# The embedding's gate as a sigmoid, its residual add on GpSimd

**Trace summary.** How to read it: one execution, slowest core, us unless ns; L and a number is a source line. 1 busy time by engine, 2 the same in 40 slices (tenths; PEclk the granted TensorE clock), 3 DMA queues, 4 the chain that set the end, 5 groups by cost and what they waited for, 6 DMA issues and landing times.

```text
span 3487.9 us, 50253 instructions; the slowest of 8 cores (3451.7 to 3487.9 us)
## 1 busy us (share of the span) xinstructions
PE 2799.6 (80%) x14538; PEld 1271.6 (36%) x14538; DVE 2099.9 (60%) x3609; ACT 1493.1 (43%) x3340; POOL 625.5 (18%) x616
## 2 busy tenths in 40 slices
PE   4777879987788889965777778989877777879895
PEld 1333434433333334422333333344333333334342
DVE  4555565666555557665656546476665655465666
ACT  3444355234454363233454534621445454346223
POOL 1222210012222200011223222000212322210001
PEclk9888999998898999986898989999988898989998
DMA  4231234331322334333453352443224442333331
GB/s 96 53 59 26 53 72 79 68 67 26 61 49 40 75 61 73 61 59 116 118 129 108 91 120 50 79 81 69 57 76 109 124 103 88 90 79 67 75 61 62
DMA packets 84057, 264.19 MB, mean 76 GB/s; under 512 B 8784, under 2 KB 14928, under 8 KB 67408
## 3 DMA queue, kind: packets, MB, share of 16 engines
q0 software_dynamic: 26368, 159.43, 25.3%
q1 hardware_dynamic: 57424, 101.56, 9.2%
HBM read 371.80 MB, written 48.56 MB: 121 GB/s over the span
## 4 chain that ended last, share of the span: by engine, by line
PE 45%; DVE 21%; issue 17%; ACT 10%; DMA 5%; SPq 1%; DVEq 1%; POOL 1%; ACTq 0%; POOLq 0%
PE pR L797 11%; PE pR L722 9%; PE pR L617 7%; PE pR L786 7%; DVE hn L1095 4%; PE pR L589 3%; DVE C L1273 2%; ACT Sf L957 2%; DVE ssm L1229 2%; ACT og L976 2%; PE pR L578 2%; DMA SQ<-lnraw 2%; DVE SQ L1086 2%; DMA hT<-xT 2%; DMA ss_out<-ssm 1%
## 5 line engine op out<-in xcount | busy, mean ns | idle before, releaser
L617 PE MATMUL pR<-w,hn 128*128 128x512 bf16 (+1 forms) x2176 | 610.6, 434 | 81.9 <-DVE ssm L1229 66.0
L722 PE MATMUL pR<-gT,w 128*128 128x512 bf16 x2048 | 483.5, 394 | 17.6 <-DVE ssm L1229 13.7
L797 PE MATMUL pR<-hn,w 128*128 128x512 bf16 x2048 | 470.0, 384 | 28.9 <-DVE C L1360 28.8
L617 PEld LDWEIGHTS pR<-w,hn 128*128 128x128 bf16 (+1 forms) x2176 | 223.3, 107 | 367.5 <-issue 208.8
L856 ACT ACTIVATE SQ<-hT 128x512 f32<-128x512 f32 (+1 forms) x288 | 180.8, 632 | 399.1 <-DVE hT L1258 207.7
L589 PE MATMUL pR<-hn,w 128*128 128x512 bf16 x1024 | 280.1, 421 | 37.4 <-DVE ssm L1229 27.1
L722 PEld LDWEIGHTS pR<-gT,w 128*128 128x128 bf16 x2048 | 202.0, 101 | 264.1 <-issue 55.5
L797 PEld LDWEIGHTS pR<-hn,w 128*128 128x128 bf16 x2048 | 197.2, 99 | 257.7 <-issue 43.7
L1258 DVE TENSOR_TENSOR hT<-hT,pR 128x512 f32<-128x512 f32 x256 | 172.3, 682 | 155.9 <-PE pR L722 155.8
L1442 POOL TENSOR_TENSOR SQ<-SQ 128x512 f32<-128x512 f32 (+1 forms) x108 | 150.7, 1395 | 634.6 <-ACT SQ L856 632.2
L748 PE MATMUL pR<-hn,w 128*128 128x512 bf16 x1024 | 259.7, 399 | 0.0
(11 more groups left out here) (179 smaller groups left out, 4329.9 us busy)
## 6 DMA issues: line engine op xcount, KB each, us to landing
w<-WAVZ POOLq DMA_DIRECT2D x32, 1024.0 KB, 8.7
w<-WO POOLq DMA_DIRECT2D x32, 1024.0 KB, 8.5
w<-WBUZ POOLq DMA_DIRECT2D x32, 1024.0 KB, 8.0
ssm<-st_in SPq DMA_DIRECT2D x128, 256.0 KB, 2.8
ss_out<-ssm SPq DMA_DIRECT2D x128, 256.0 KB, 3.1
w<-WAQF POOLq DMA_DIRECT2D x32, 512.0 KB, 5.5
w<-WG POOLq DMA_DIRECT2D x16, 1024.0 KB, 8.1
w<-WBV POOLq DMA_DIRECT2D x16, 1024.0 KB, 11.5
```

The source lines that it names most:

```text
L617: ins = mm(pp[0:M, :], lhsT=hn[:, kt, lt * 128:lt * 128 + M], rhs=w[:, kt, :], start=(kt == 0), stop=(kt == 7))
L722: ins = mm(pp[:, :], lhsT=w[:, a, (m % 4) * 128:(m % 4 + 1) * 128], rhs=gT[:, 8 * g + a, 512 * b:512 * b + 512], start=(a == 0), stop=(a = ...
L797: ins = mm(pp[:, :], lhsT=w[:, kt, off:off + 128], rhs=hn[:, kt, 512 * b:512 * b + 512], start=(kt == 0), stop=(kt == 7))
```

**Old kernel.**

- time, median of 3 runs: 3679.05 us (3493.32 to 3724.0)
- the profiled execution: time, span: 3488.9 us, 3487.9 us (slowest core; the cores 3451.7 to 3487.9)
- granted TensorE clock, by core: 0.907 to 0.914
- PE busy: 2799.6 us, 80%
- VectorE (DVE) busy: 2099.9 us, 60%, 3609 instructions
- ScalarE (ACT) busy: 1493.1 us, 43%
- GpSimd (POOL) busy: 625.5 us, 18%, 616 instructions
- chain that ended last: PE 45%, DVE 21%, issue 17%, ACT 10%, DMA 5%

**Computes.**

```python
for i in range(DEPTH):                       # 4 layers: HGRN2 mixer (even), gated MLP (odd)
    hn = rmsnorm(h, norm_mix[i])
    y = mixer_i(hn)                          # ends in a projection 2048 -> 1024
    h = h + y
    gate = jax.nn.sigmoid(rmsnorm(h, norm_ple[i]) @ w_ple_gate[i])   # 1024 -> 1024
    h = h + gate * (p[i] @ w_ple_proj[i])                            # 256 -> 1024
return rmsnorm(h, norm_final)
```

**Patch.** ScalarE computes the gate with its sigmoid function in place of tanh of half the argument. VectorE multiplies gate and projection, in one pass. The add to the residual is an instruction of GpSimd, which waits for VectorE's product, for the add before it and for the mixer's add to the same tile. The first ScalarE pass of the next mixer that reuses `TG` waits for the last of these adds.

```diff
--- before.py
+++ after.py
@@ -1017,7 +1017,7 @@
                 k = PLE[(st,) + a]
                 act.wait_ge(s_r, R[key])
                 act.wait_ge(s_h, k - 2)
-                fn(out=TG[k % 2][:, 0:n], in_=ring[slot(key)][:, 0:n], func=AF.Tanh, scale=0.5).then_inc(s_e[slot(key)], 1)
+                fn(out=TG[k % 2][:, 0:n], in_=ring[slot(key)][:, 0:n], func=AF.Sigmoid).then_inc(s_e[slot(key)], 1)
 
             def ple(*a):
                 gate("ple", a, 512)
@@ -1031,7 +1031,7 @@
                 M = 128 if lt < 8 else 16
                 t = TG[k % 2]
                 act.wait_ge(s_r, R[key])
-                act.wait_ge(s_h, PLE["ple2", i - 1, p] if p == 1 else PLE["ple", i - 1, p, 1, 7])
+                act.wait_ge(s_h, PLE["ple", i - 1, p, 1, 7])
                 act.wait_ge(s_b0, BL[i, p])
                 act.wait_ge(s_vr, k - 2)
                 act.wait_ge(s_g2, k - 1)
@@ -1264,23 +1264,18 @@
                     done(("out2", i, p, 0))
                 tt(out=hT[:, :, 1024:1040], in0=hT[:, :, 1024:1040], in1=ring[slot(key)][:, 0:128].rearrange("p (m s) -> p m s", s=16), op=ALU.add).then_inc(s_e[slot(key)], 1)
 
-            def gated(st, a, n, h_):
+            def gated(st, a, n):
                 kg, kp = ("g" + st,) + a, ("p" + st,) + a
-                k = PLE[(st,) + a]
-                t = TG[k % 2][:, 0:n]
+                t = TG[PLE[(st,) + a] % 2][:, 0:n]
                 done(kg)
                 dve.wait_ge(s_r, R[kp])
-                stt(out=t, in0=t, scalar=1.0, in1=ring[slot(kp)][:, 0:n], op0=ALU.add, op1=ALU.mult).then_inc(s_e[slot(kp)], 1)
-                done(kp)
-                if st == "ple2":
-                    t = t.rearrange("p (m s) -> p m s", s=16)
-                stt(out=h_, in0=t, scalar=0.5, in1=h_, op0=ALU.mult, op1=ALU.add).then_inc(s_h, 1)
+                tt(out=t, in0=t, in1=ring[slot(kp)][:, 0:n], op=ALU.mult).then_inc(s_e[slot(kp)], 1)
 
             def ple(i, p, b, m):
-                gated("ple", (i, p, b, m), 512, hT[:, m, 512 * b:512 * b + 512])
+                gated("ple", (i, p, b, m), 512)
 
             def ple2(i, p):
-                gated("ple2", (i, p), 128, hT[:, :, 1024:1040])
+                gated("ple2", (i, p), 128)
 
             def bset(i, p, part):
                 j = i // 2
@@ -1451,6 +1446,23 @@
                     pool.wait_ge(s_o, RB[before(c) + (2 * b + 1,)])
                 tt(out=qtil[:, 512 * b:512 * b + 512], in0=X[0][:, :], in1=X[1][:, :], op=ALU.mult).then_inc(s_qt, 1)
 
+            def gated(st, a, t, h_):
+                pool.wait_ge(*read(("p" + st,) + a))
+                pool.wait_ge(s_h, PLE[(st,) + a] - 1)
+                if st == "ple2":
+                    pool.wait_ge(*read(("out2", a[0], a[1], 1)))
+                else:
+                    pool.wait_ge(*read(("out", a[0], a[1], 1) + a[2:]))
+                tt(out=h_, in0=h_, in1=t, op=ALU.add).then_inc(s_h, 1)
+
+            def ple(i, p, b, m):
+                a = (i, p, b, m)
+                gated("ple", a, TG[PLE[("ple",) + a] % 2], hT[:, m, 512 * b:512 * b + 512])
+
+            def ple2(i, p):
+                t = TG[PLE["ple2", i, p] % 2][:, 0:128].rearrange("p (m s) -> p m s", s=16)
+                gated("ple2", (i, p), t, hT[:, :, 1024:1040])
+
             def sprep(i, p, h):
                 c = (i, p, h)
                 pool.wait_ge(*read(("sprep",) + c))
@@ -1494,7 +1506,7 @@
                 tt(out=mr[:, 3, 0:nt], in0=mr[:, 2, 0:nt], in1=half[:, 0:nt], op=ALU.pow).then_inc(s_mp, 1)
 
             pool.wait_ge(s_setup, 4)
-            run(dict(w=w, nsq=nsq, qk=qk, sprep=sprep, tl=tl, tls=tls, bstat=bstat))
+            run(dict(w=w, nsq=nsq, ple=ple, ple2=ple2, qk=qk, sprep=sprep, tl=tl, tls=tls, bstat=bstat))
 
 
         def program_sp():
```

**Outcome.** Change in run time: +0.39%.

Over 20 runs of each kernel the ratio of after to before is **1.0039, with a 95% interval of 1.0026 to 1.0052**: 0.39% slower, 13.6 us of 3490. (The medians of all runs, 3504.14 us after and 3577.47 us before, can't be compared: in part of the runs one half of the chip was disturbed, and the ratio leaves those out.) The forecast was the right side, slower by 1.3%, and its size was too large by a factor of over 3. In the profiled executions the mean span of the eight cores went from 3466.3 to 3486.0 us, that of the slowest core from 3487.9 to 3494.6 us; the granted clock was 0.905 to 0.909 after, 0.907 to 0.914 before.

The account below looks back on a forecast made before the run. TensorE bounds most of the span, but not the embedding stage, where it waits on VectorE and GpSimd. 16 half stages x 3.3 us = 53, of which 48 taken, on 3679.05 give 3727 us, range 3680 to 3780.

Parts of the forecast that it names:

- the stage is not bound by TensorE: Embedding stage: TensorE reaches the next norm's matmul early and waits 4.75 us for VectorE's last square sum.
- the two engines stand in each other's way: Embedding stage: VectorE and GpSimd hardly overlap when both read two SBUF operands; 3.95 us of work took 3.92.
- the tiles ahead of it stay as they are: Embedding half stage, tiles ahead of the stretch from tile 3 to the norm matmul: no change in time.
- the tail: Tile 3's gate product to the norm matmul: about 16.7 us against 13.4, 3.3 us later per half stage.
- the gate's function costs ScalarE nothing that counts: Gate on ScalarE, sigmoid in place of tanh: no cost that counts.
- The strongest way to come out not slower: Embedding: engines overlap more, VectorE rids itself of 5.5 us per half stage, 88 us go: 3591 us; faster by over 2%: 5%.
- GpSimd starting late at each hand-over: Embedding hand-overs to GpSimd: 5 us per half stage, over 2% slower; slower by over 2%: 32%.

**Why the prediction was right in direction and wrong in size.**

The change takes VectorE's pass that adds the gated projection to the residual (0.69 us on each of eight tiles of a block) and makes it a GpSimd add, and computes the gate with a sigmoid. Measured: 1.0039 (1.0026 to 1.0052), predicted 1.013, or 3727 us on a median of 3679.05, range 3680 to 3780. **The main cause of the loss is that GpSimd's add and VectorE's passes with two SBUF operands hardly overlap: VectorE was freed of passes that took 104 us, and its busy time fell by only 29.** The forecast had this mechanism; what made its size wrong is a term that it put at nothing, the tiles at the front of a block.

A block is the stretch from one norm matmul of TensorE to the next, with VectorE's gate products of tiles 1 to 7 in it and often that of the next block's tile 0; the stage has eight first and eight second blocks. The front is what lies ahead of tile 3's product, the tail what follows its end.

- **Right: the stage is not bound by TensorE, and the two engines stand in each other's way.** That was read from one pair of scaling passes that took 3.44 us beside GpSimd and 1.41 without. After the change a pair beside a residual add takes 2.42, and the add 1.58 in place of 1.27. With the norm's reciprocal root moved to PSUM, so that the scaling passes read one SBUF operand, the pair took 1.40 beside an add of 1.27, and in the stage the same change then saved 16.1 us (607.0 to 590.9) where it costs 20.0 (623.9 to 643.9). So the shared reads of the scaling passes are worth 36 us to the change in this stage, more than the whole loss there. The Trainium skill says so in its GPSIMD Engine Reference, section Specifications: GpSimd's SBUF interfaces are shared with VectorE, and instructions of VectorE with two SBUF inputs contend. By that rule, the trace agrees, with the numbers above.
- **Wrong, and the largest error: "the tiles ahead of it stay as they are".** The forecast counted three of GpSimd's square sums in the tail after the change. That is where they are. But in the kernel before two of the three ran ahead of tile 3's product, in the front (in all 64 first blocks of the eight cores, and in 56 of the 64 second ones), and VectorE's passes ran into them there: this is where the pair of scaling passes took 3.44 us. The forecast added them to the tail and did not take them out of the front. With the add alone on GpSimd, the gate still a tanh, tile 3's product starts 12.93 us behind the norm matmul in the first blocks, where it started at 14.35, and 12.66 in the second, where it was 13.98: 8 x 1.42 + 8 x 1.32 = 22 us given back. Nearly all of it comes from the step from tile 2's product to tile 3's, 4.55 to 2.95 us in the first blocks and 4.22 to 2.94 in the second. The step before, which had no square sum beside it, became 0.2 us longer (2.74 to 2.97): with the add cut to 16 of 512 columns it took 1.95, so the pass that left VectorE was worth 0.8 us, and the reads of the full add took 1.0 back.
- **Right in what it forecast, too large in what it compared with: the tail.** From the end of tile 3's product to the next norm matmul I forecast 16.7 us in place of 13.4, +3.3. With the add alone it measured 16.2 us in the first blocks and 17.2 in the second, 16.7 in the mean. But 13.4 was read from one short block of one core; the mean before was 13.8 and 14.4. So the tail grew by 2.4 and 2.8: 8 x 2.4 + 8 x 2.8 = 41 us where 53 were worked out, of which I took 48. That the sum came out at 16.7 is partly luck: it adds up the SBUF time of both engines as if that were the length, and with three square sums a block moved from GpSimd to VectorE, by the same count 1.8 us less, the stage took 644.8 us against 644.3.
- **Left out: the stretch ahead.** The second norm of the embedding waits behind tile 0's two VectorE passes. One of them is gone: 160.8 to 154.4 us, 6 us given back.
- **Wrong: "the gate's function costs ScalarE nothing that counts".** I looked at the loads in front of the gate, 24 before and after, and not at what comes behind it. Six embedding stages are followed by a mixer. Its first ScalarE pass follows tanh without a load in all six, and the sigmoid in none: 76 table loads against 70. The load stands ahead of the norm's last square. With the sigmoid alone the stage was 7.1 us longer, 6.0 of them in the six blocks that have such a load; by its loads it would be 6 x 1.28 = 7.7. The Trainium skill has the rule in ScalarE: Activation LUTs, section Table sets: the hidden batching unit: functions are loaded as sets, and a switch between sets is a load. By that rule, the trace agrees.

The sum as it measured: 41 - 22 - 6 = 13 us for the add, and 7 for the sigmoid, 20 of the 20.8 seen in the stage. The mean span of the cores grew by 19.7 us. The timed ratio is of the slowest core of each run and stands for 13.6 us (9.1 to 18.1); in the profiled execution before, the slowest core lost its time outside this stage (2820.8 us there, the others 2787.6 to 2812.0). Why the rest is 6 us short wasn't tried.

The strongest way to come out not slower, that the engines overlap, came true only in part: with the scaling passes alone freed of the contention, by the root in PSUM, the kernel after the change took 0.9912 of the time before (0.9871 to 0.9953), and the kernel before with the same root 0.9948 (0.9910 to 0.9985). The other rival was GpSimd starting late at each hand-over, priced at 5 us a block. With the add cut to 16 columns, all waits kept, the kernel took 0.9792 (0.9701 to 0.9882), and the stage 101 us less than after the change and 81 less than before. So the hand-overs alone don't make the kernel slower; the add's length and its reads do.

**What to carry to other kernels.**

Before work goes from VectorE to GpSimd, look at what VectorE does beside it: here passes with two SBUF operands hardly overlapped with a two-operand GpSimd add, and passes with one operand in PSUM did. So either move the work beside PSUM readers, or put a shared operand in a PSUM bank that is idle; here that took 0.5% off the kernel without the change (0.9948, 0.9910 to 0.9985), and in the stage it turned the change from a loss into a gain. When new work pushes older work down an engine's queue, count the older work once: take it out of where it stood when you add it to where it goes. Take the length that you compare with from all the blocks, not from one. And look for a table load in front of the function that comes after the one you change, not only of the one itself.

**What the runs showed of the hardware that I had not expected.**

- The slowing is nearly complete, and the rows look as if the instruction that comes second waits for the first. A pair of scaling passes takes 1.41 us alone and 2.42 beside a GpSimd add of 128 x 512 f32 that starts 0.28 us behind it; the add, 1.27 us alone, then takes 1.58. Where the add is first it loses nothing: an add of 1.26 us ran beside a square sum on VectorE that started 0.15 us behind it and took 1.66 in place of 0.68. Of the 1,536 scaling passes of 512 columns after the change 936 took at most 0.76 us and 392 took 1.74 to 1.81, with 208 in between. With one operand of the pair in PSUM the slowing of both is gone (pair 1.40, add 1.27; every pass 0.73 to 0.75).
- One operand in PSUM is enough: the gate product, which reads PSUM and SBUF, took 0.67 to 0.69 us in all 1,024 cases of the eight cores, before and after the change, beside GpSimd or not.
- A GpSimd add of 16 columns took 0.21 to 0.23 us in the 256 cases in which VectorE ran no pass with two SBUF operands at its start, and 0.53 in the median of the 768 in which it ran one (up to 0.69). A short instruction on GpSimd pays for its neighbour's length.
- From tanh to the mixer's gelu or silu there was no table load in any of six places; from the sigmoid there was one of 1.28 us each time.
